# Splitting the first weight slab of the merge and of the second block's last stage in two parts

### Which function is being tuned?

```python
# first block, each layer (o_a, o_b, o_c: the outputs of three attentions)
g = jax.nn.sigmoid(gates.reshape(Bsz, L, N_BRANCHES, D_MODEL))   # gates: columns of u @ w_in
merged = (g[:, :, 0] * (o_a.reshape(Bsz, L, -1) @ w_a)
          + g[:, :, 1] * (o_b.reshape(Bsz, L, -1) @ w_b)
          + g[:, :, 2] * (o_c.reshape(Bsz, L, -1) @ w_c))
return merged @ w_o
...
# second block, each layer
mix = jnp.concatenate([o_sb, o_mla, o_rwkv], axis=-1) @ w_o
x = layer_norm(DEEPNORM_ALPHA * x + mix, ln1_g, ln1_b)
u_act, u_gate = jnp.split(x @ ffn_w_up, 2, axis=-1)
hid = jax.nn.gelu(causal_depthwise_conv(u_act, ffn_conv_w, ffn_conv_b), approximate=False) * u_gate
x = layer_norm(DEEPNORM_ALPHA * x + hid @ ffn_w_down, ln2_g, ln2_b)
```

### What was edited?

The opening slab of the merge, and that of the second block's last stage, is split in two instructions on ScalarE and two on VectorE: columns 0 to 1023 first, with semaphores of their own, then the rest. TensorE waits for the leading part and starts with it, and waits for the rest where it first needs it: in the merge ahead of gate 1, in the second block after four of the first tile's eight chunks. All later slabs are split whole, as before. To give the first round its own waits, TensorE's loop over the merge is written out, so that its four rounds stand one after the other in the code; the loops of the other engines stay.

```diff
+            FIRST = 1024
...
-                    with pe.Fori(0, DC // 2) as it:
+                    for it in range(DC // 2):
                         for q in range(2):
                             for j in range(3):
-                                if j != 1:
+                                if (it, q, j) == (0, 0, 0):
+                                    pe.wait_ge(S["part_lo"], 1)
+                                elif j != 1 or (it, q) == (0, 0):
                                     pe.wait_ge(S["w_lo"], it * 4 + (2 * q + (j == 2) + 1))
...
-                    for k in range(2):
-                        act.wait_ge(landed[k], 16)
-                        split_w_hi(act, WC, k, k + 1, SLOT)
+
+                    act.wait_ge(landed[0], 16)
+                    nc.scalar.activation(WC[1][:, 0, 0:FIRST], WC[0][:, 0, 0:FIRST], ACT.Copy).then_inc(S["part_hi"], 1)
+                    nc.scalar.activation(WC[1][:, 0, FIRST:SLOT], WC[0][:, 0, FIRST:SLOT], ACT.Copy).then_inc(S["w_hi"], 1)
+                    act.wait_ge(landed[1], 16)
+                    split_w_hi(act, WC, 1, 2, SLOT)
...
-                    for k in range(2):
-                        split_w_lo(dve, WC, k, k + 1, SLOT)
+                    for ready, cols, done in (("part_hi", slice(0, FIRST), "part_lo"), ("w_hi", slice(FIRST, SLOT), "w_lo")):
+                        dve.wait_ge(S[ready], 1)
+                        nc.vector.tensor_tensor(WC[2][:, 0, cols], WC[0][:, 0, cols], WC[1][:, 0, cols].bitcast(F32), ALU.subtract)\
+                          .then_inc(S[done], 1)
+                    split_w_lo(dve, WC, 1, 2, SLOT)
...
-                        if half == 0 and n % 2 == 0:
+                        if half == 0 and n == 0:
+                            pe.wait_ge(S["part_lo"], 1)
+                        elif half == 0 and n % 2 == 0:
                             pe.wait_ge(S["w_lo"], n // 2 + 1)
...
                         for c in range(DC):
+                            if half == 0 and n == 0 and c == FIRST // 256:
+                                pe.wait_ge(S["w_lo"], 1)
...
-                        nc.scalar.activation(WO_hi[:, k, :], src, ACT.Copy).then_inc(S["w_hi"], 1)
+
+                        if k == 0:
+                            nc.scalar.activation(WO_hi[:, k, 0:FIRST], src[:, 0:FIRST], ACT.Copy).then_inc(S["part_hi"], 1)
+                        cols = slice(FIRST if k == 0 else 0, 2048)
+                        nc.scalar.activation(WO_hi[:, k, cols], src[:, cols], ACT.Copy).then_inc(S["w_hi"], 1)
...
+                        src = W2[0][:, k, :] if k < 2 else WO_raw[:, k, :]
+                        if k == 0:
+                            dve.wait_ge(S["part_hi"], 1)
+                            nc.vector.tensor_tensor(WO_lo[:, k, 0:FIRST], src[:, 0:FIRST], WO_hi[:, k, 0:FIRST].bitcast(F32),
+                                                    ALU.subtract).then_inc(S["part_lo"], 1)
+                        cols = slice(FIRST if k == 0 else 0, 2048)
                         dve.wait_ge(S["w_hi"], k + 1)
```

More of the change, by code:

```diff
@@ L169, in build @@
             "solved", "alpha_in", "ahead", "rv", "ln_out", "scaled_in", "state_ready",
-            "lora_landed", "slab_lo", "kept_exp", "factored", "biased", "weighed", "spread", "turned", "next_hi", "next_lo", "scanned", "added", "u_lo_dve")}
+            "lora_landed", "slab_lo", "kept_exp", "factored", "biased", "weighed", "spread", "turned", "part_hi", "part_lo", "next_hi", "next_lo", "scanned", "added", "u_lo_dve")}
         def close_block():
@@ L2741, in wo_lo @@
                     def wo_lo(k):
+                        src = W2[0][:, k, :] if k < 2 else WO_raw[:, k, :]
[4 more added lines that the diff above has]
+                        cols = slice(FIRST if k == 0 else 0, 2048)
                         dve.wait_ge(S["w_hi"], k + 1)
-                        src = W2[0][:, k, :] if k < 2 else WO_raw[:, k, :]
-                        nc.vector.tensor_tensor(WO_lo[:, k, :], src, WO_hi[:, k, :].bitcast(F32), ALU.subtract).then_inc(S["w_lo"], 1)
+                        nc.vector.tensor_tensor(WO_lo[:, k, cols], src[:, cols], WO_hi[:, k, cols].bitcast(F32), ALU.subtract)\
+                          .then_inc(S["w_lo"], 1)
                     def evict(half, n):
```

### What does the profiler show before the change?

How to read it: one execution, slowest core, us unless ns; L and a number is a source line. 1 busy time by engine, 2 the same in 40 slices (tenths; PEclk the granted TensorE clock), 3 DMA queues, 4 the chain that set the end, 5 groups by cost and what they waited for, 6 DMA issues and landing times. The chain is left out here.

```text
span 3646.0 us, 55671 instructions
## 1 busy us (share of the span) xinstructions
PE 3420.2 (94%) x22956; PEld 2779.8 (76%) x22956; DVE 1649.5 (45%) x2578; ACT 1339.6 (37%) x2023; POOL 963.0 (26%) x627
## 2 busy tenths in 40 slices
PE   7989999999899999999996999899997999899997
PEld 6777787888677768878875758888885768798885
DVE  4886334413249643341312566454423366454423
ACT  4646333313255443332322353343312443343322
POOL 2425001434333330034444341131101332231100
PEclk9999999999999899999998999999998999999998
DMA  3210222222221012222222200213231200112221
GB/s 131 86 35 26 75 100 93 93 93 102 83 93 70 1 54 100 91 93 94 93 91 100 81 1 4 74 56 103 92 103 47 100 12 3 53 59 99 93 103 46
DMA packets 38807, 266.83 MB, mean 73 GB/s; under 512 B 4800, under 2 KB 5184, under 8 KB 7616
## 3 DMA queue, kind: packets, MB, share of 16 engines
q1 hardware_dynamic: 38592, 263.74, 20.4%
HBM read 261.63 MB, written 2.10 MB: 72 GB/s over the span
## 5 line engine op out<-in xcount | busy, mean ns | idle before, releaser
L1366 POOL TENSOR_TENSOR w_lo_f<-raw_f,w_hi_f 128x2048 fp32r<-128x2048 f32 x60 | 277.4, 4623 | 394.1 <-ACT w_hi_f L380 394.1
L392 PE MATMUL ps<-u_hi,w_hi_d 128*128 128x512 f32 (+1 forms) x768 | 289.8, 377 | 6.7 <-POOL u_lo L2716 6.2
L393 PE MATMUL ps<-u_lo,w_hi_d 128*128 128x512 f32 (+1 forms) x768 | 286.8, 373 | 0.0
L394 PE MATMUL ps<-u_hi,w_lo_d 128*128 128x512 f32 (+1 forms) x768 | 286.7, 373 | 0.0
L386 DVE TENSOR_TENSOR w_lo_d<-raw_d,w_hi_d 128x2048 fp32r<-128x2048 f32 x66 | 153.6, 2328 | 266.8 <-ACT w_hi_d L380 266.2
L380 ACT ACTIVATE w_hi_f<-raw_f 128x2048 fp32r<-128x2048 f32 x64 | 122.2, 1912 | 261.0 <-PE ps L394 249.7
L392 PE MATMUL ps<-hid_hi,w_hi_f 128*128 128x512 f32 x512 | 201.8, 394 | 13.3 <-POOL w_lo_f L1366 13.3
L392 PE MATMUL ps<-u_hi,w_hi_f 128*128 128x512 f32 x512 | 202.0, 394 | 8.5 <-POOL u_lo L330 8.5
L394 PE MATMUL ps<-u_hi,w_lo_f 128*128 128x512 f32 x512 | 203.8, 398 | 0.0
L394 PE MATMUL ps<-hid_hi,w_lo_f 128*128 128x512 f32 x512 | 203.7, 398 | 0.0
L393 PE MATMUL ps<-hid_lo,w_hi_f 128*128 128x512 f32 x512 | 203.0, 397 | 0.0
(11 more groups left out here) (419 smaller groups left out, 8432.6 us busy)
## 6 DMA issues: line engine op xcount, KB each, us to landing
raw_d<-in_w SPq DMA_DIRECT2D x70, 1024.0 KB, 4.8
raw_f<-in_w SPq DMA_DIRECT2D x64, 1024.0 KB, 4.8
raw_c<-in_w SPq DMA_DIRECT2D x40, 1088.0 KB, 5.0
raw_a<-in_w SPq DMA_DIRECT2D x36, 1024.0 KB, 4.8
raw_p<-in_w SPq DMA_DIRECT2D x24, 1024.0 KB, 4.9
wo_raw<-in_w SPq DMA_DIRECT2D x4, 1024.0 KB, 6.2
cst<-in_cst SPq DMA_DIRECT2D x1, 2112.0 KB, 8.4
h<-in_x SPq DMA_DIRECT2D x8, 256.0 KB, 4.7
```

The costliest lines, as they stand in the source:

```text
L392: nc.tensor.matmul(out, w_hi, x_hi, start=start, stop=False)
L393: nc.tensor.matmul(out, w_hi, x_lo, start=False, stop=False)
L394: return nc.tensor.matmul(out, w_lo, x_hi, start=False, stop=stop)
L1366: nc.gpsimd.tensor_tensor(WF[2][:, k % 2, :], WF[0][:, k % 2, :], WF[1][:, k % 2, :].bitcast(F32), ALU.subtract).then_inc(S["w_lo"], 1)
```

### How fast was the old version?

| | |
|---|---|
| Time, median of 3 runs | 3650.15 us (3640.86 to 3650.84) |
| Profiled execution, its own time | 3647.98 us |
| Span of its profile | 3646.0 us |
| TensorE busy | 3420.2 us (94%), 22,956 matmuls |
| TensorE weight loads | 2779.8 us (76%) |
| VectorE busy | 1649.5 us (45%) |
| ScalarE busy | 1339.6 us (37%) |
| GpSimd busy | 963.0 us (26%) |
| Mean granted TensorE clock | 0.967 of full speed |
| DMA, mean | 73 GB/s, 266.83 MB |

### Did it help?

The edit hardly moved the run time (-0.36%).

The changed kernel takes 3634.56 us (median of 7 runs, 3629.12 to 3637.80); the kernel before, timed beside it, 3648.27 us (7 runs, 3640.86 to 3651.28). The ratio is 0.9964, with a 95% interval of 0.9952 to 0.9977: about 13 us are won (8 to 18 us by the interval). The profiled execution took 3635.22 us, with a span of 3633.2 us, against 3646.0 us before.

A forecast was written before the change was run, and what follows sets the result against it. TensorE was taken to bound the kernel, idle at four stage openings until the first weight slab is split. Starts sooner by 2 x (2.1 + 1.9) = 8 us, all on the path, gave 3642 us, range 3635 to 3649.

The forecast's parts named there:

- the earlier start: Four stage openings: TensorE starts about 2.1 us sooner per merge, 1.9 us per second block; 8 us in sum.
- the clock's part: First products at the openings run at granted clock 0.50; the 8 us stand or 4 us remain, depending on the rise.
- the rise stays where it was: Openings: clock rises at the same moment although work starts sooner, so only 4 us remain; held less likely, no chance given.
- it comes sooner with the work: Openings: clock rises sooner with the work, so the 8 us stand; held likelier, no number given for its chance.
- the forecast's likelier case of a change within 0.3%: Whole kernel: time changes by no more than 0.3%, chance 0.67; faster by over 0.3% had 0.28.
- No second stop: Merge and second block: rear part ready some 1.3 us after TensorE's start, so TensorE should not stop again.
- The loop written out: TensorE's merge loop, laid out four times: rows show no cost of its jump back, so no gain added.
- the strongest counter-case: Longer straight code starves TensorE's queue: 1.8 us in each of eight bodies, 15 us lost, 3657 us; slower over 0.3%: 0.05.

### Why the prediction had the earlier start right and the clock's part too small

The main cause of the measured gain is that TensorE's first product at four stage openings starts sooner, 7.4 us in sum, and that the products then ran at half clock for a shorter time, which gave 2.8 us more in the traced execution. The kernel went from 3648.27 to 3634.56 us (ratio 0.9964, 0.9952 to 0.9977). With the slab cut and the loop written out in the same way, but with the openings as late as before (idle times of 6.6 and 7.2 us, since the two splitting engines were kept from overlapping), it took 3646.06 against 3645.60 us, ratio 1.0005 (0.9995 to 1.0016): without the earlier start nothing is won. How much of the gain the second part makes is not settled.

- **How much sooner the first product starts.** Forecast were 2.1 us in each merge and 1.9 us in the second block, 8 us in all, from parts of 1.05 us on ScalarE and 1.2 us on VectorE. Measured were 1.99, 1.94, 1.72 and 1.72 us, 7.4 us in all, with parts of 1.06 and 1.23 us. The step held. The leading part itself was ready 2.16 and 1.92 us sooner, as forecast; the missing 0.6 us lies behind it, as TensorE began 0.31 us (merge) and 0.24 us (second block) after the part was done, and before the change 0.14 and 0.06 us after the whole slab. The forecast's 1.96 and 2.38 us for one slab's split in the merge, and 1.86 and 2.25 us in the second block, are halves of rows in which two slabs overlap; one slab alone took 2.0 and 2.42, and 1.92 and 2.29 us, which changes little. The Trainium skill's page "VectorE: DVE Perf Modes", in its section on the TRN2 errata, says that VectorE's and ScalarE's instructions that read from SBUF pay a fixed cost each, and gives (N + 151) / 0.96 ns for an fp32 tensor_tensor add of N columns, from which 1.224 us is an estimate for 1,024 columns; the trace agrees for this subtraction, with 1.23 us, and with 2.29 us for the whole slab of 2,048.
- **What brings the earlier start.** The forecast put it down to the leading part alone. It did not see that the cut by itself lets VectorE take the first part while ScalarE makes the second. With TensorE waiting for both parts the openings were still 1.0 us (merge) and 0.8 us (second block) sooner, and the kernel took 3635.03 us against 3646.90 (ratio 0.9969, 0.9957 to 0.9981); with the loop kept as well, 3637.31 against 3645.60 (0.9976, 0.9966 to 0.9986). Conversely, with the leading part taken at once and the overlap forbidden, it took 3634.90 against 3642.41 (0.9976, 0.9967 to 0.9985). Either way suffices for a gain, and these times do not tell the two apart, though the first product came 7.4 us sooner in sum with the leading part taken at once and 3.5 us with both parts waited for.
- **The clock, the step that missed.** The forecast weighed two cases: the rise stays where it was (4 us remain of 8), or it comes sooner with the work (8 us stand). In the traced execution of the change it did neither, and came sooner by more than the work did: the stretch at 1.2 GHz behind the first product was 4.0 to 4.6 us, not 5.7 to 6.0, and so the openings gave 10.2 us, not 7.4. The forecast had nothing for this, and 2.8 us were found. That alone does not carry the result beyond the forecast's likelier case of a change within 0.3%: 10.2 us are 0.28% of the time, and 0.36% were measured, with an interval from 0.23% to 0.48%. The predicted 3642 us compares with 3634.56, just below the range of 3635 to 3649; the ratio applied to the 3650.15 us from which the forecast started is 3637 us.
- **Why the stretch differs.** It does not follow the idle time ahead of it. After 7.0 us of idle time it was 5.9 us in the kernel before and 3.0 us in the kernel with the split in the merge alone, at the same opening; after 5.6 us of idle time it was 3.5 us with TensorE waiting for both parts, and after 4.55 us it was 4.6 us in the change. The Trainium skill's page "TensorE: Matmul & The Clock Gate", under "What's actually happening", says that the gate's timing does not restart with a kernel, so that the moment of the rise depends on where the first matmul falls, by about 500 ns either way. The runs agree in that the idle time does not set the stretch, but it spreads from 2.9 to 6.1 us over the four openings of the eight traces, and there the measurement decides. Each kernel was traced once, so whether the stretch at one opening is the same from one execution to the next is not shown.
- **No second stop.** TensorE was said not to wait for the rear part, and the profile after has no such wait: its only waits for these tiles are the 9.1 and 10.6 us at the four openings. This held.
- **The loop written out.** It was given no gain, and a slower kernel of 3657 us was the strongest counter-case, by a starved queue. Neither came: the merge's products kept the same lead of 2.84 us through all four rounds, the waits on TensorE's own queue were 3.7 us before and after, and the kernel with the loop written out but no earlier start stood at 1.0005.

What stays open is how much of the gain the shorter half-speed stretches bring. The traces are of single executions, but the mean granted clock of every execution is on record: 0.9687 over the 7 of the change, 0.9671 over 51 of the kernel before, and 0.9668 over the 12 of the kernel with the slab cut but no earlier start. As an estimate, the 0.0016 between the first two are some 6 us of a span of 3640 us. The 7.4 us by which the idle time became shorter were nearly all at half clock, as TensorE's clock fell 4.2 us ahead of the first product in the merge before; so half of them, 3.7 us, has to be taken off, and about 2 us are left for the products. In the same way about 4 us are left with TensorE waiting for both parts and the loop written out (0.9688 beside 0.9672), 3 us with the loop kept (0.9683 beside 0.9670), and nothing with the leading part taken at once and the overlap forbidden (0.9681 beside 0.9671), though its starts are those of the change. Each of these is uncertain by a microsecond or two. Of the 12.8 us between the two spans, 10.2 us lie at the four openings; the other 2.6 us are spread over stages that the change does not touch, where single executions differ by as much and more.

### What carries over to other kernels?

Where two engines prepare a tile in turn and a third waits for it at the head of a stage, cutting that first tile in two offers two ways to an earlier start: the two engines overlap, and the third can begin on the leading part. The two do not add up here: with the leading part taken at once, the first product started no sooner with the overlap than without it. Look first at how long the third engine stands idle with the data at hand, since below that a smaller leading part brings nothing (here 4.56 us, where 512 columns made the start no earlier than 1,024). Where TensorE comes out of idle time at half clock, price an earlier start with a spread of about a microsecond for each opening (here an opening gained from nothing to 1.3 us beyond its earlier start), and trust the timed ratio over one trace.

### What did the runs show that was not expected?

- With a leading part of 512 columns in the merge, TensorE took 4.56 us from its last product to the first of the next block although that part had been ready for 1.3 us (375.83 against 377.11 us): an idle time that the view of waits puts down to "issue", and that the faster split did not shorten.
- A cut by itself, with nothing else waiting on the parts, made the openings 0.8 to 1.0 us sooner.
- The gain is not in proportion to the starts: in the traces 3.5 us of earlier starts gave 7.7 us at the openings, and 7.4 us gave 10.2 us. The timed ratios agree: with 3.5 us of earlier starts 0.9969 and 0.9976 were measured (loop written out, and kept), and their intervals leave at least 6.9 and 5.1 us.
- The granted clock accounts for much of the spread between executions of one kernel: in 23 executions, the kernel before took from 3637.54 us, at a mean granted clock of 0.970, to 3657.86 us, at 0.964. As an estimate, the 0.006 between them are some 22 us of the span, and the times are 20 us apart.
- In the traces of two kernels, the one with the split in the merge alone and the one with the leading part taken at once and the overlap forbidden, the products of layer 2's merge came every 233 ns, not every 229 as in the other six, at the same granted clock of 1.00 and without a gap, which cost some 4 us by the end of that stage. The windows view of these two kernels, and of the kernel before, over 100 us of this merge:

```profile
1400.00:1500.00 100.00, 100.00 (x431) 80.98 (x430) 40.28 (x38) 27.61 (x26) 0.00 (x0) 1.00 0.28 94
```

```profile
1400.00:1500.00 100.00, 100.00 (x430) 81.03 (x429) 40.66 (x39) 28.51 (x28) 0.00 (x0) 1.00 0.29 100
```

```profile
1400.00:1500.00 100.00, 100.00 (x439) 82.04 (x438) 37.43 (x34) 29.81 (x28) 0.00 (x0) 1.00 0.25 89
```

These are 431 and 430 products against 439 in the same time. In layer 1's merge the same two traces kept the 229 ns. What sets the pace there is not known from these runs.
